# Token rows of a routed expert layer: scattered once to device memory by expert slot and loaded per expert, in place of a selection product per expert

### Which function is being tuned?

```python
def moe_swiglu(h, w_router, wg, wu, wd):
    t = h.reshape(-1, D_MODEL)                       # D_MODEL = 1024
    probs = jax.nn.softmax((t @ w_router).astype(jnp.float32), axis=-1)
    top_p, top_i = lax.top_k(probs, TOP_K)           # 2 of 8
    top_p = top_p / jnp.sum(top_p, axis=-1, keepdims=True)
    gates = jnp.sum(jax.nn.one_hot(top_i, N_EXPERTS) * top_p[..., None], axis=-2)
    def expert(acc, xs):
        wg_e, wu_e, wd_e, g_e = xs                   # 1024x2816, 1024x2816, 2816x1024
        y = (jax.nn.silu(t @ wg_e) * (t @ wu_e)) @ wd_e
        return acc + g_e[:, None] * y, None
    out, _ = lax.scan(expert, jnp.zeros_like(t), (wg, wu, wd, gates.T))
```

### What was edited?

The token rows after the norm, `XS`, are written to a new tensor `expert_inputs` in device memory by six indirect DMAs of GpSimd, row by row to the place of their expert and slot, once the table of places is made. SyncE loads the 512 KB of an expert's rows into `xg`, expert 1's after all units of expert 0, and those of e+1 after unit 18 of e. The tensor is filled with zeros early, in the first layer. Expert 0 keeps its selection product, now in plain fp32 on `XS` (six matmuls in place of twelve). The high and low parts `XSp` are gone, with the `Sel` of the later experts and ScalarE's copies of their banks.

```diff
 # SyncE
-            with sp.Fori(1, N_EXPERTS) as e:
+            def load_input(e):
+                sp.wait_ge(gt_mm, 2 * e)
+                rows = x_rows[e * P:(e + 1) * P, :] if isinstance(e, int) else x_rows[bass.ds(e * P, P), :]
+                sp.dma_start(xg, rows).then_inc(x_in, 16)
+
+            sp.wait_ge(x_sent, 16 * 2 * NT)
+            load_input(1)
+            with sp.Fori(1, N_EXPERTS - 1) as e:
                 for q in range(NU):
                     load_unit(e, q)
+                    if q == INPUT_AT:
+                        load_input(e + 1)
+            for q in range(NU):
+                load_unit(N_EXPERTS - 1, q)
 # GpSimd
             pool.dma_start(v_s, V[0:NSMP, 2, :]).then_inc(v_out, 16)
+            pool.memset(blank, 0.0).then_inc(s_zero, 1)
+            pool.wait_ge(s_zero, 2)
+            for hf in range(2):
+                pool.dma_start(x_rows[:, hf * 512:(hf + 1) * 512].rearrange("(n p) c -> p n c", p=P),
+                               blank.unsqueeze(1).to_broadcast([P, NITEM, 512])).then_inc(y_zero, 16)
...
-            for part in range(2):
-                pool.memset(XSp[part][NSMP:P, 2, :].bitcast(f32), 0.0).then_inc(s_zero, 1)
+            pool.memset(XS[NSMP:P, 2, :], 0.0).then_inc(s_zero, 1)
...
+            pool.wait_ge(table_done, 1)
+            for t in range(NT):
+                for c in range(2):
+                    R = slice(0, ROWS[t])
+                    pool.indirect_dma_start(x_rows[:, :], bass.IndirectOffsetOnAxis(ap=row_i[R, NT * c + t:NT * c + t + 1], axis=0),
+                                            XS[R, t, :], None).then_inc(x_sent, 16)
 # ScalarE
-            for t in range(NT):
-                R = slice(0, ROWS[t])
-                act.wait_ge(nxs, t + 1)
-                A(XSp[0][R, t, :], XS[R, t, :], ACT.Copy).then_inc(xs_hi, 1)
...
-                    if j == ROWS_AT and nxt:
-                        gathered_rows(e + 1)
 # VectorE
+            dve.wait_ge(y_zero, 32)
             link(CP(cqTp[0], cqg))
...
-            def select(e, first=False):
-
-                if not first:
-                    dve.wait_ge(ga_mm, 2 * e)
-                link(CP(posc, item_pos[:, bass.ds(e, 1), :].rearrange("p a t -> p (a t)")))
-                for t in range(NT):
-                    i = TS(Sel[:, t, :], iota, posc[:, t:t + 1], None, ALU.is_equal)
-                i.then_inc(sel_done, 1)
...
-            for t in range(NT):
-                R = slice(0, ROWS[t])
-                dve.wait_ge(xs_hi, t + 1)
-                dve.wait_ge(ntr, 14 + 6)
-                TT(XSp[1][R, t, :], XS[R, t, :], XSp[0][R, t, :].bitcast(f32), SUB).then_inc(xs_lo, 1)
             dve.wait_ge(lg_mm, 1)
...
-            link(CP(item_pos[:, 0:8, :], g3(PO).rearrange("p t e -> p e t")))
+            for t in range(NT):
+                i = TS(Sel[:, t, :], iota, gt[:, PO, 8 * t:8 * t + 1], None, ALU.is_equal)
+            i.then_inc(sel_done, 1)
...
-                    if j == SELECT_AT and nxt:
-                        count[0] = pass_base + e
-                        select(e + 1)
...
-            link(CP(row_i[:, :], gt[:, 18, 8:8 + 2 * NT]))
+            CP(row_i[:, :], gt[:, 18, 8:8 + 2 * NT]).then_inc(table_done, 1)
 # TensorE
-            def gather_mm(e):
-                pe.wait_ge(sel_done, e + 1)
+            def gather_mm():
+                pe.wait_ge(sel_done, 1)
                 for hf in range(2):
                     for t in range(NT):
-                        for part in range(2):
-                            i = mm(bank[6 + hf][:, :], Sel[:, t, :], XSp[part][:, t, hf * 512:(hf + 1) * 512],
-                                   start=(t == 0 and part == 0), stop=(t == NT - 1 and part == 1))
+                        i = mm(bank[6 + hf][:, :], Sel[:, t, :], XS[:, t, hf * 512:(hf + 1) * 512],
+                               start=(t == 0), stop=(t == NT - 1))
                     i.then_inc(ga_mm, 1)
 
-            def gather_tr(e):
+            def gather_tr(e, loaded=True):
+                if loaded:
+                    pe.wait_ge(x_in, 16 * e)
+                    pe.wait_ge(xg_lo, 2 * e)
                 for hf in range(2):
-                    pe.wait_ge(xg_done, 2 * e + hf + 1)
+                    if not loaded:
+                        pe.wait_ge(xg_done, hf + 1)
                     for k in range(4):
                         i = T(bank[6 + hf][:, k * P:(k + 1) * P], xg[:, (4 * hf + k) * P:(4 * hf + k + 1) * P], ident)
                     i.then_inc(gt_mm, 1)
...
-                    if j == GATHER_AT and nxt:
-                        gather_mm(e + 1)
                     if j == GATHER_TR_AT and nxt:
                         gather_tr(e + 1)
```

More of the change, by code:

```diff
@@ L179, in yoco_step @@
         dense_high_part = [area(W_KB + 48 + 8 * i, UNIT, r=True) for i in range(4)]
-        Sel = area(32, NT, P, r=True)
+        Sel = area(32, NT, P)
         xg = area(36, D_MODEL)
@@ L187, in yoco_step @@
         yg = area(56, D_MODEL)
-        XSp = (area(82.5, NT, D_MODEL, r=True), area(60.5, NT, D_MODEL, r=True))
+        blank = area(58.5, 512)
         gt = area(102.5, 24, 24)
-        item_pos = area(105, NITEM, NT)
-        posc = area(105.5, NT)
         top_gate = area(105.25, 2, NT)
@@ L198, in yoco_step @@
         y_rows = nc.dram_tensor("expert_rows", (NITEM * P, D_MODEL), f32, kind="Internal").ap()
+        x_rows = nc.dram_tensor("expert_inputs", (NITEM * P, D_MODEL), f32, kind="Internal").ap()
         y_of = (area(82.5, NT, D_MODEL), area(60.5, NT, D_MODEL))
@@ L259, in yoco_step @@
         raw_ready = [sem(f"unit_loaded{i}") for i in range(9)]
-        (u_hi, u_lo, unit_used, xs_hi, xs_lo, e_low, xg_hi, xg_lo, e_silu, e_h, e_tr, e_trd, sel_done, ga_mm, y_done,
+        (u_hi, u_lo, unit_used, e_low, xg_hi, xg_lo, e_silu, e_h, e_tr, e_trd, sel_done, ga_mm, y_done,
          y_stored, all_stored, y_zero, y_added) = (sem(n) for n in (
-             "unit_high", "unit_split", "unit_used", "rows_high", "rows_split", "expert_hT_split", "gathered_high",
+             "unit_high", "unit_split", "unit_used", "expert_hT_split", "gathered_high",
              "gathered_split", "expert_silu", "expert_h", "expert_h_tr", "expert_hT",
@@ L265, in yoco_step @@
         y_back = [sem(f"expert_y_back{t}") for t in range(NT)]
+        x_sent, x_in = sem("expert_inputs_sent"), sem("expert_inputs_loaded")
         def rows_of(w, a, b):
@@ L326, in yoco_step @@
         hi_slot, hi_last, _ = cycle([6] * 3 + [5] * 3)
-        SELECT_AT = 6
-        GATHER_AT, ROWS_AT, GATHER_TR_AT = 7, 8, 9
+        GATHER_TR_AT = 9
+        INPUT_AT = 18
         def split_in(j, nxt):
@@ L421, in further @@
         def further(eng, body):
-            eng.wait_ge(table_done, 1)
+            eng.wait_ge(table_done, 2)
             n = eng.value_load(cnt_i[0:1, 0:1], min_val=0, max_val=MAX_EXTRA)
@@ L475, in _ @@
                 load_unit(0, q)
-            with sp.Fori(1, N_EXPERTS) as e:
+            def load_input(e):
[5 more added lines that the diff above has]
+            with sp.Fori(1, N_EXPERTS - 1) as e:
                 for q in range(NU):
                     load_unit(e, q)
+                    if q == INPUT_AT:
+                        load_input(e + 1)
+            for q in range(NU):
+                load_unit(N_EXPERTS - 1, q)
             def sp_further(i):
+                load_input(i + N_EXPERTS)
                 e = sp.value_load(cnt_i[0:1, bass.ds(i + 1, 1)], min_val=0, max_val=N_EXPERTS - 1)
@@ L534, in _ @@
             pool.wait_ge(s_zero, 4)
+            pool.wait_ge(y_zero, 32)
             for o in range(MAX_EXTRA):
                 pool.dma_start(y_rows[(N_EXPERTS + o) * P:(N_EXPERTS + o + 1) * P, :], yg).then_inc(y_zero, 16)
+            pool.wait_ge(table_done, 1)
[4 more added lines that the diff above has]
+                                            XS[R, t, :], None).then_inc(x_sent, 16)
             pool.wait_ge(all_stored, 1)
@@ L845, in prologue, with gathered_rows @@
                     high(e, q)
-            def gathered_rows(e):
+            def gathered_rows():
                 for hf in range(2):
-                    act.wait_ge(ga_mm, 2 * e + hf + 1)
+                    act.wait_ge(ga_mm, hf + 1)
                     A(xg[:, hf * 512:(hf + 1) * 512], bank[6 + hf][:, :], ACT.Copy).then_inc(xg_done, 1)
@@ L888, in pass_act @@
                 if isinstance(e, int) and e == 0:
-                    act.wait_ge(y_zero, 16 * MAX_EXTRA)
+                    act.wait_ge(y_zero, 16 * (MAX_EXTRA + 2))
                 else:
@@ L900, in _ @@
             A(gt[:, 1, :], gt[:, 1, :], ACT.Exp).then_inc(lg_exp, 1)
-            gathered_rows(0)
+            gathered_rows()
             gathered(0, 0)
@@ L909, in act_further @@
                 prologue(e)
-                gathered_rows(e)
                 gathered(e, 0)
@@ L1461, in pass_dve @@
                         low(e, q)
-            select(0, True)
             low(0, 2)
@@ L1480, in _ @@
```

(11 more changed lines are left out.)

### What does the profiler show before the change?

One profiled execution on the slowest core, in us unless ns is written; L12 is line 12 of the kernel. 1 busy time (PEld: TensorE's weight loads), 2 busy tenths in 40 slices (PEclk: granted clock), 3 DMA queues, 4 the chain that ended last, 5 costly groups with the idle time before them and its releaser, 6 DMA issues.

```text
span 1779.4 us, 24507 instructions
## 1 busy us (share of the span) xinstructions
PE 1687.0 (95%) x8758; PEld 1419.2 (80%) x8758; DVE 1243.8 (70%) x1621; ACT 960.0 (54%) x1195; POOL 83.4 (5%) x152
## 2 busy tenths in 40 slices
PE   7999999999988899999997999999999999999994
PEld 6798999999866767777775788888888888888883
DVE  5467365553567575556538988898898888898884
ACT  5343343432434454444423677776777777677772
POOL 0000000000001102211101000000000000000001
PEclk9999999999989999999998999999999999999997
DMA  8442443443341101110015799999998999999993
GB/s 315 138 132 94 142 142 143 144 143 123 113 151 31 31 4 45 42 29 29 30 59 214 274 350 376 352 378 350 366 377 336 384 345 380 346 378 350 379 369 111
DMA packets 73932, 377.81 MB, mean 212 GB/s; under 512 B 8528, under 2 KB 19040, under 8 KB 36800
## 3 DMA queue, kind: packets, MB, share of 16 engines
q1 hardware_dynamic: 64256, 351.82, 52.3%
q0 software_dynamic: 6720, 16.15, 2.9%
q10 hardware_dynamic: 2880, 8.83, 1.3%
HBM read 368.23 MB, written 8.54 MB: 212 GB/s over the span
## 4 chain that ended last, share of the span: by engine, by line
issue 47%; PE 39%; DVE 9%; ACT 2%; DMA 1%; POOL 0%; DVEq 0%; SPq 0%; POOLq 0%; ACTq 0%; PEldq 0%
PE bank L1562 11%; PE bank L1564 11%; PE bank L1563 11%; PE bank L1838 2%; DVE sks L1261 1%; ACT at L782 1%; PE bank L1758 1%; DVE rs_t L941 1%; DVE rs_t L942 0%; DVE st L1315 0%; DMA at<-in_w_in 0%; PE bank L1891 0%; PE bank L1783 0%; PE bank L1822 0%; PE bank L1805 0%
## 5 line engine op out<-in xcount | busy, mean ns | idle before, releaser
L1562 PE MATMUL bank<-at_r,at_r 128*128 128x512 f32 (+3 forms) x2076 | 758.8, 365 | 12.3 <-DVE at_r L1175 2.4
L1564 PE MATMUL bank<-at_r,at_r 128*128 128x512 f32 (+3 forms) x2076 | 748.6, 361 | 0.0
L1563 PE MATMUL bank<-at_r,at_r 128*128 128x512 f32 (+3 forms) x2076 | 748.3, 360 | 0.0
L1340 DVE TENSOR_TENSOR at_r<-at,at_r 128x2048 fp32r<-128x2048 f32 x264 | 597.1, 2289 | 78.8 <-ACT at_r L822 73.8
L822 ACT ACTIVATE at_r<-at 128x2048 fp32r<-128x2048 f32 x264 | 496.3, 1914 | 1.5 <-PE bank L1564 1.5
L1562 PEld LDWEIGHTS bank<-at_r,at_r 128*128 128x128 f32 (+1 forms) x2076 | 388.3, 187 | 66.5 <-DVE at_r L1340 4.6
L1564 PEld LDWEIGHTS bank<-at_r,at_r 128*128 128x128 f32 (+1 forms) x2076 | 388.2, 187 | 54.6
L1563 PEld LDWEIGHTS bank<-at_r,at_r 128*128 128x128 f32 (+1 forms) x2076 | 388.8, 187 | 50.3
L952 DVE TENSOR_TENSOR at_r<-at,at_r 128x2048 fp32r<-128x2048 f32 x56 | 128.1, 2289 | 102.0 <-ACT at_r L579 101.9
L579 ACT ACTIVATE at_r<-at 128x2048 fp32r<-128x2048 f32 x57 | 109.0, 1913 | 131.9 <-PE bank L1564 124.3
L1261 DVE TENSOR_REDUCE sks<-at 128x8 f32<-128x1024 f32 x64 | 77.8, 1216 | 79.1 <-ACT at L782 79.1
(11 more groups left out here) (315 smaller groups left out, 1343.8 us busy)
## 6 DMA issues: line engine op xcount, KB each, us to landing
at<-in_m_un SPq DMA_DIRECT2D x264, 1024.0 KB, 4.9
at<-in_d_gu SPq DMA_DIRECT2D x22, 1024.0 KB, 4.8
at<-in_w_in SPq DMA_DIRECT2D x16, 1024.0 KB, 6.3
at<-in_d_down SPq DMA_DIRECT2D x11, 1024.0 KB, 4.9
at<-in_w_out SPq DMA_DIRECT2D x8, 1024.0 KB, 4.9
at<-in_c_lat POOLq DMA_DIRECT2D x64, 128.0 KB, 2.3
at<-in_w_o SPq DMA_DIRECT2D x2, 2048.0 KB, 10.2
expert_rows<-at ACTq DMA_DIRECT2D x8, 512.0 KB, 8.8
```

The source lines that it names most:

```text
L1340: TT(low_part[raw_slot[q]], raw[raw_slot[q]], high_part[hi_slot[q]].bitcast(f32), SUB).then_inc(u_lo, 1)
L1562: mm(out, xh, wh, start=first, stop=False)
L1563: mm(out, xh, wl, start=False, stop=False)
L1564: return mm(out, xl, wh, start=False, stop=last)
```

### What were the times without the change?

| | before |
|---|---|
| median of three executions | 1778.08 us (1777.38 to 1781.95) |
| the profiled execution's span | 1779.4 us |
| TensorE busy | 1687.0 us, 95% |
| weight loads of TensorE | 1419.2 us, 80% |
| VectorE busy | 1243.8 us, 70% |
| ScalarE busy | 960.0 us, 54% |
| GpSimd busy | 83.4 us, 5% |
| HBM read, written | 368.23 MB, 8.54 MB |

### Faster or slower?

The kernel now needs 1.2% less time.

The changed kernel takes 1758.24 us (median of four executions, 1756.2 to 1760.37) against 1777.73 us; the ratio is 0.9879, with a 95% interval of 0.9868 to 0.9891. That is 19.5 us less. The profiled execution of the changed kernel has a span of 1756.1 us.

A forecast was written before the change was run, and what follows sets the result against it. TensorE was taken to set the pace in the expert stage, with the DMA engines as the narrow place. 1778.1 - 19.2 (selection products) + 0.5 (before expert 0) + 0.6 (losses) = 1760 us, range 1753 to 1770.

The forecast's parts named there:

- The main cause: Expert stage, TensorE full: experts 1 to 7 lose twelve selection products each, 7 x 2.75 = 19.2 us gained.
- The price of a product: Expert stage: matmuls of 512 columns start 0.23 us apart, so an expert's twelve cost about 2.75 us.
- Relief of the other engines: Expert passes: VectorE and ScalarE lose work too, which gives them room but no time.
- Ahead of expert 0: Before the first expert, terms roughly cancel: about -0.5 us at best, +0.5 us as the likely sum.
- about 2.4 us gained on VectorE: Before expert 0: without three subtractions the router's chain starts some 2 us earlier; two small copies (0.4 us) go.
- the fp32 gather: Expert 0's gather as six plain fp32 products: 5.7 us at full clock, perhaps 7.5 from a slow start, against 4.73.
- the likely sum: Net of the terms before the first expert: +0.5 us on the kernel's time.
- the best case of the forecast: Net of the terms before the first expert: about -0.5 us on the kernel's time.
- The narrow place: DMA engines in an expert's pass: 35.65 MB need 380 GB/s of about 388; expected to hold.
- 0.6 us allowed for losses: Expert passes: DMA expected to hold, with perhaps 1 us lost here and there; +0.6 us in the sum.
- the forecast of 18 us: Whole kernel: gain from 1778.1 to 1760 us, summed as -19.2 + 0.5 + 0.6.

### Why was the prediction right?

**The main cause.** The forecast was 1760 us, and the kernel takes 1758.24. What it gains is time of the matrix engine itself. The twelve selection matmuls of an expert stood in a stage where TensorE was busy 99.66 us of every 100, so taking them out shortens every pass by what they cost there: from 96.84 to 94.14 us, 2.70 us, and 18.9 us in seven passes. With twelve matmuls of the same shape put back on TensorE alone, a pass took 96.84 us again and the kernel 1780.9 us, beside 1779.51 us of the kernel before at that time. With only the work put back that had been taken off VectorE and ScalarE, a pass stayed at 94.14 us and the kernel at 1758.44 us.

**The price of a product.** The forecast took 0.23 us for a matmul of 512 columns, the distance between two starts, and not the 0.39 us of its row: twelve make 2.75 us, measured 2.70. By the rows' own length it would have been 12 x 0.39 = 4.7 us a pass and 33 us in all, which is far off.

**Relief of the other engines.** The forecast counted the work taken off VectorE and ScalarE as room and no time. In the passes that was right. VectorE was busy 88 us of 100 and still set nothing.

**Ahead of expert 0.** The forecast was a balance: about 2.4 us gained on VectorE, 1 to 3 us lost by the fp32 gather, 0.5 us lost as the likely sum and 0.5 us gained at best. In the kernel with VectorE's and ScalarE's share put back in the passes, whose first 906 us ran like those of the kernel before, the gather started 2.6 us earlier and its transposes 0.5 us earlier, the best case of the forecast. It was not always so: five executions had the same code in this stretch, two gained 0.5 us on the kernel before, and three lost 0.5, 1.0 and, in the changed kernel's own, 1.7 us. In the ten us from the start of the gather the granted clock was 0.84 in the two and 0.69 to 0.79 in the three. The gather itself, put at 5.7 to 7.5 us, took 6.85 to 8.42 us. So the two terms were the right ones and nearly cancel, the middle of the five lies at the forecast's 0.5 us lost, and which way the sum falls changes from execution to execution.

**What the forecast left out.** Ten small VectorE operations on the table of extra passes went too, and they stood between expert 0's input and its first block. TensorE's wait for VectorE there fell from 2.90 to 0.67 us. With the ten operations put back it was 2.8 us again, in one execution.

**The narrow place.** The forecast saw the DMA engines as the risk: 380 GB/s needed, about 388 available, worked out from rate over share, with 0.6 us allowed for losses, a figure that it took from no row. The 380 is what the trace shows (378 to 381 GB/s in five of six 100 us stretches). The 388 was too low, and the passes lost nothing that shows (2.70 us gained of the 2.75 forecast): with four more 512 KB loads in each pass the engines carried 402 GB/s with TensorE still busy 99.66 of 100 us. That run took about 4 us longer than the changed kernel. Its trace shows TensorE held by late units only at the end of expert 0's pass: there its edit made SyncE stand 9.9 us for the added loads before it issued the next weights, and the DMA engines ran empty. The loss is thus one of order and not of rate. The Trainium skill, "DMA: Bandwidth & Descriptors", section "Where 436 GB/s comes from", puts the port ceiling at 435 GB/s and says that for transfers between HBM and SBUF a limit near 358 per core binds, half of a memory stack's 716. With one core at work the traces go against the lower figure: 402 GB/s held for 100 us stretches.

**The sum.** 18.9 us in the passes, 2.2 in the wait for the table, 0.5 ahead of expert 0, less 2.1 us at the end (from the last store to the end of the span it took 24.3 us before and 26.4 after), make 19.5, which is the measured difference of the medians. That it meets to a tenth is chance: the terms ahead of expert 0 and at the end come from single executions and vary between them by more than 2 us, and with the changed kernel's own 1.7 us lost ahead of expert 0 the sum is 17.3. Only the 18.9 us are firm. Of the forecast of 18 us, too, the closeness is part luck: it missed the table's 2 us of gain and 2 us of loss at the end, and the two cancel.

**What stays open.** From the issue of the last store to the first fetch of the results it took 4.6 us before and 7.0 in the changed kernel; it was 6.5 to 7.1 us in three of the experiments and 4.5 in the fourth, the one with VectorE's and ScalarE's work put back. The store itself landed in 2.6 to 3.4 us in all of them. No run isolates the cause, nor that of the remaining 2 us by which the kernel with the products put back exceeded its forecast.

### What carries over to other kernels?

Price a removed matmul by the distance between starts in the stage where it stood, and count it in full only if the engine is full there; the rows' own lengths overstate it, here by 0.39 to 0.23. Work taken off an engine that is 88% busy may be worth nothing in a steady loop, while ten operations of 0.2 us in a serial stretch ahead of the loop were worth 2 us here. When a change trades engine time for traffic, the rate over the busy share may be too low an estimate of what the DMAs can carry, as it was here (388 against 402 measured); look also for the highest rate that a slice of the trace already shows. And when an experiment adds work, look whether the wait that comes with it, and not the work, is what costs.

### What did the runs show of the hardware?

The DMA engines of this one core carried more than their busy share suggested. At a share of 0.94 they moved 365 GB/s, which reads as a ceiling near 388; at 0.99 to 1.00 they moved 402, and in expert 0's pass, where the scatter came on top, single slices of 2.4 us reached 436. The slices of 980 to 1075 us of the changed kernel, from the DMA view:

```profile
DMA  8999999999999999999999999999999999899997
GB/s 310 300 267 412 436 428 414 428 414 428 436 417 424 424 379 390 379 383 314 424 359 404 410 424 373 386 376 352 390 404 404 410 424 359 338 317 404 335 379 324
```

The granted clock of single executions differed in the dense layers although their instructions up to there were the same apart from the zero fill: 0.90 in the kernel before against 1.00 in the changed one between 60 and 95 us, before the zero fill begins at 104 us. Two profiled executions can thus differ by 5.6 us, more than some of the terms judged here. For this reason the terms were taken from distances within one execution, and the result from the medians.
